# One stage for the mixer's closing norm and the output projection

### Which function is being tuned?

```python
    # rwkv7_mixer, after the recurrence
    y = ys.transpose(1, 0, 2, 3)
    mu = jnp.mean(y, axis=-1, keepdims=True)
    var = jnp.mean(jnp.square(y - mu), axis=-1, keepdims=True)
    y = ((y - mu) * lax.rsqrt(var + GN_EPS)).reshape(B, S, RWKV_WIDTH)
    y = y * ln_x_w.astype(f32) + ln_x_b.astype(f32)
    bonus = jnp.sum(r_h * k_h * r_k.astype(f32), axis=-1, keepdims=True) * v_h
    y = (y + bonus.reshape(B, S, RWKV_WIDTH)) * g
    ...
    # first_block
        x = x + jnp.concatenate([y_dsa.astype(x.dtype), y_rwkv], axis=-1) @ w_out[l]
    ...
    # second_block: the modulation, whose 2048 x 12288 product is spread over earlier stages
        mod = c_act @ w_ada[l] + b_ada[l]
```

### What was edited?

The stage `rw` ends with the recurrence. The norm moves into the stage `wout`, as one block with the product. The product's chunks follow `ORDER_OUT`: first those of the first two column blocks that need only rows from sparse attention (chunks 0 to 3), then the others; the transposes of the normed rows stand before the fourth chunk. `w_out` uses ring slots 0 to 3; slots 4 to 7 hold eight modulation chunks, whose products stand behind each of the first eight chunks. The square of the norm moves to ScalarE. `gate` and `kk` live in what becomes `x1`, so x is loaded after the transposes; v and the bonus get buffers of their own.

```diff
+            self.product(pe, j, ring.buf[:, j % RING]).then_inc(ring.free[j % RING], 1)
         self.used += n
+
+    def product(self, pe, j, tile):
+        part, k = divmod(j, KT)
+        for b in range(4):
+            mm = self.chip.nc.tensor.matmul(self.bank(part)[32 * b:32 * b + 32], self.c(k), tile[:, b],
+                                            start=(k == 0), stop=(k == KT - 1))
+        return mm
...
         cur = st.sb("cur", [P, T, CUR])
-        sig_w, rate, gate, kk = (st.sb(n, [P, T, AW]) for n in ("sig_w", "rate", "gate", "kk"))
-        pool_ = st.sb("pool", [P, 8 * 2048])
+        sig_w, rate = (st.sb(n, [P, T, AW]) for n in ("sig_w", "rate"))
+        kk, gate = (x1[:, t].rearrange("p (t n) -> p t n", t=T) for t in range(T))
+        pool_ = st.sb("pool", [P, 7 * 2048])
         state = st.sb("state", [P, 2, Q * RN])
         masks = st.sb("masks", [P, HG0 - RW0])
-        bonus, norm, stat, newton = (st.sb(n, [P, T, RH]) for n in ("bonus", "norm", "stat", "newton"))
+        norm, stat, newton = (st.sb(n, [P, T, RH]) for n in ("norm", "stat", "newton"))
         lam = st.sb("lam", [P, Q, 2 * T])
         mask = lambda n: masks[:, COL[n][0] - RW0:COL[n][0] - RW0 + H]
-        part = lambda i, n=1: pool_[:, 2048 * i:2048 * (i + n)]
+        place = (0, 1, None, 2, 3, 4, 5, 6)
+        part = lambda i, n=1: vt[:] if i == 2 else pool_[:, 2048 * place[i]:2048 * (place[i] + n)]
...
+ORDER_OUT = [(0, 0), (0, 1), (1, 0), (1, 1), (0, 2), (0, 3), (1, 2), (1, 3)] + [(b, c) for b in (2, 3) for c in range(KC)]
+
+
+def mix_output(chip, mixT, x1, vt, bonus, ada, weights, next_weights):
+
...
+    body, turns_at, spare = len(ORDER_OUT), 3, 8
...
+    pair = lambda b: slice((b % 2) * T, (b % 2) * T + T)
+    last = lambda b: max(j for j, at in enumerate(ORDER_OUT) if at[0] == b)
+    spare_slot = lambda n: FEW + n % FEW
+    ada.end(72)
+    with Stage(chip, "wout") as st:
+        split = Split(st, ring, mixT, body, slots=FEW)
+        lnr = st.sb("lnr", [P, 2, AW])
+        norm, stat, newton = (st.sb(n, [P, T, RH]) for n in ("norm", "stat", "newton"))
+        x_in, left, rows_in, dve, centred, squared, asked, rooted, ready, turned, moved = (
+            st.sem(n) for n in ("x_in", "left", "rows_in", "dve", "centred", "squared", "asked", "rooted", "ready",
+                                "turned", "moved"))
         with nc.Block() as block:
             @block.sync
             def _(sp):
                 sp.dma_start(lnr[:, 0], row(d["ln_x_w"])).then_inc(rows_in, 16)
                 sp.dma_start(lnr[:, 1], row(d["ln_x_b"])).then_inc(rows_in, 16)
-                ada.load(sp, 80)
-                ada.end(80)
-                chip.ring.first(sp, next_weights)
+                for j in range(body):
+                    b, c = ORDER_OUT[j]
+                    if j == spare:
+                        sp.wait_ge(turned, 4)
+                        sp.dma_start(x1[:], d["x"][0].rearrange("(t p) n -> p t n", p=P)).then_inc(x_in, 16)
+                    ring.load(sp, j % FEW, weights(0, b * KC + c), ring.loads[j % FEW] + j // FEW + 1)
+                    if j < spare:
+                        s = spare_slot(j)
+                        ring.load(sp, s, ada.source(0, j), ring.loads[s] + j // FEW + 1)
+                for s in range(RING):
+                    ring.loads[s] += (body if s < FEW else spare) // FEW
+                ada.loaded += spare
+                for s in (4, 5, 6, 7, 0, 1, 2, 3):
+                    ring.load(sp, s, next_weights(0, s), ring.loads[s] + 1)
+                    ring.loads[s] += 1
+
+            @block.tensor
+            def _(pe):
+                def turn_rows():
+                    pe.wait_ge(ready, 1)
+                    for g in range(4):
+                        if g == 3:
+                            pe.wait_ge(moved, 1)
+                        for q in range(4):
+                            kt, t = 2 * g + q // T, q % T
+                            mm = nc.tensor.transpose(bank[:, 4 + g % 3, q * P:(q + 1) * P], sq[:, t, kt * P:(kt + 1) * P],
+                                                     chip.c("ident"))
+                        mm.then_inc(turned, 1)
+
+                ada.use(pe, 8)
+                split.begin_tensor(pe)
+                for j in range(body):
+                    b, c = ORDER_OUT[j]
+                    if j == turns_at:
+                        turn_rows()
+                    if c == 0 and b >= 2:
+                        pe.wait_ge(left, b - 1)
+                    split.use(pe, j, 0, lambda t, b=b: bank[:, pair(b).start + t], split.parts,
+                              c * KC, c == 0, c == KC - 1)
+                    if j < spare:
+                        s = spare_slot(j)
+                        pe.wait_ge(ring.full[s], 16 * (ring.uses[s] + j // FEW + 1))
+                        ada.product(pe, ada.used + j, ring.buf[:, s]).then_inc(ring.free[s], 1)
+
+            @block.scalar
+            def _(sc):
+                hi = lambda first, end: split.chunks(split.hi, sc, 0, first, end)
+                for q in range(2):
+                    split.part_hi(q)
+                sc.wait_ge(centred, 1)
+                nc.scalar.activation(sq, y, ACT.Square).then_inc(squared, 1)
+                hi(0, 1)
+                root(nc, stat[:], norm[:], asked, rooted)
+                hi(1, 5)
+                for g in range(4):
+                    sc.wait_ge(turned, g + 1)
+                    nc.scalar.copy(mixT[:, NH + 2 * g:NH + 2 * g + 2],
+                                   bank[:, 4 + g % 3].rearrange("p (k s) -> p k s", k=2)).then_inc(moved, 1)
+                for q in range(2, KC):
+                    sc.wait_ge(moved, 2 * (q - 1))
+                    split.part_hi(q)
+                hi(5, spare + 3)
+                s = spare_slot(spare - 1)
+                sc.wait_ge(ring.free[s], ring.uses[s] + spare // FEW + 1)
+                ada.row_out(sc)
+                hi(spare + 3, body)
 
             @block.vector
             def _(ve):
                 step = Steps(ve, dve)
+                lo = lambda first, end: split.chunks(split.lo, ve, 0, first, end)
+
+                def leave(b):
+                    split.done(ve, last(b))
+                    n = slice(b * NB, (b + 1) * NB)
+                    nc.vector.tensor_tensor(x1[:, :, n], x1[:, :, n], bank[:, pair(b)], ALU.add).then_inc(left, 1)
+
                 step(nc.vector.tensor_reduce(stat[:], heads(y), AX.X, ALU.add))
                 step(nc.vector.tensor_scalar(stat[:], stat[:], 1.0 / RN, None, ALU.mult))
-                step(nc.vector.tensor_tensor(heads(y), heads(y), over(stat[:], 3, RN), ALU.subtract))
-                step(nc.vector.tensor_tensor(sq[:], y, y, ALU.mult))
-                step(nc.vector.tensor_reduce(stat[:], heads(sq[:]), AX.X, ALU.add))
+                nc.vector.tensor_tensor(heads(y), heads(y), over(stat[:], 3, RN), ALU.subtract).then_inc(centred, 1)
+                split.part_lo(ve, 0)
+                ve.wait_ge(squared, 1)
+                step(nc.vector.tensor_reduce(stat[:], heads(sq), AX.X, ALU.add))
                 step(nc.vector.tensor_scalar(stat[:], stat[:], 1.0 / RN, 64e-5, ALU.mult, ALU.add))
-                inverse_root(nc, step, stat[:], norm[:], newton[:], asked, rooted)
-                step(nc.vector.tensor_tensor(heads(v), heads(v), over(bonus[:], 3, RN), ALU.mult))
+                ve.sem_inc(asked, 1)
+                lo(0, 1)
+                split.part_lo(ve, 1)
+                ve.wait_ge(rooted, 1)
+                step(nc.vector.reciprocal(norm[:], norm[:]))
+                step(nc.vector.tensor_tensor(newton[:], norm[:], norm[:], ALU.mult))
+                step(nc.vector.tensor_tensor(newton[:], newton[:], stat[:], ALU.mult))
+                step(nc.vector.tensor_scalar(newton[:], newton[:], -0.5, 1.5, ALU.mult, ALU.add))
+                step(nc.vector.tensor_tensor(norm[:], norm[:], newton[:], ALU.mult))
                 step(nc.vector.tensor_tensor(heads(y), heads(y), over(norm[:], 3, RN), ALU.mult))
+                lo(1, 2)
                 ve.wait_ge(rows_in, 32)
                 step(nc.vector.tensor_tensor(y, y, over(lnr[:, 0], 1, T), ALU.mult))
                 step(nc.vector.tensor_tensor(y, y, over(lnr[:, 1], 1, T), ALU.add))
+                lo(2, 3)
+                step(nc.vector.tensor_tensor(heads(v), heads(v), over(bonus[:], 3, RN), ALU.mult))
                 step(nc.vector.tensor_tensor(y, y, v, ALU.add))
-                step(nc.vector.tensor_tensor(sq[:], y, gate[:], ALU.mult))
-                ve.sem_inc(ready, 1)
...
+                nc.vector.tensor_tensor(sq, y, gate, ALU.mult).then_inc(ready, 1)
+                lo(3, 5)
+                for q in range(2, KC):
+                    split.part_lo(ve, q)
+                for j in range(5, body + 2):
+                    if j < body:
+                        lo(j, j + 1)
+                    if j - 2 in [last(b) for b in range(D // NB)]:
```

(29 more changed lines are left out.)

### What did one profiled run look like?

One profiled execution on the slowest core, in us unless ns is written; L12 is line 12 of the kernel. 1 busy time (PEld: TensorE's weight loads), 2 busy tenths in 40 slices (PEclk: granted clock), 3 DMA queues, 4 the chain that ended last, 5 costly groups with the idle time before them and its releaser, 6 DMA issues. The chain is left out here.

```text
span 3274.9 us, 43838 instructions
## 1 busy us (share of the span) xinstructions
PE 3084.1 (94%) x17864; PEld 2449.0 (75%) x17864; DVE 2071.6 (63%) x2333; ACT 1512.8 (46%) x1821; POOL 20.0 (1%) x10
## 2 busy tenths in 40 slices
PE   8999978978899999999899988999998999999997
PEld 7888855956787676666688867777776788888885
DVE  4557546355868778785548857665576566555565
ACT  4345422233656556574444464455444344444443
POOL 0000002000000000000000000000000000000000
PEclk9999979989999999999999999999999999999998
DMA  7989877086978778794476653475665555555552
GB/s 269 332 270 336 270 241 291 25 312 224 341 263 315 265 279 321 245 334 152 140 234 219 219 175 124 167 248 170 238 226 204 205 181 190 183 189 184 187 184 73
DMA packets 358322, 739.09 MB, mean 226 GB/s; under 512 B 19978, under 2 KB 118423, under 8 KB 344584
## 3 DMA queue, kind: packets, MB, share of 16 engines
q1 hardware_dynamic: 342916, 711.64, 63.1%
q10 hardware_dynamic: 15236, 25.06, 2.1%
HBM read 710.00 MB, written 26.65 MB: 225 GB/s over the span
## 5 line engine op out<-in xcount | busy, mean ns | idle before, releaser
L286 DVE TENSOR_TENSOR moe_w_lo<-ring,moe_w_hi 128x1024 fp32r<-128x1024 f32 x384 | 463.9, 1222 | 173.3 <-ACT moe_w_hi L276 164.3
L286 DVE TENSOR_TENSOR mx_w_lo<-ring,mx_w_hi 128x1024 fp32r<-128x1024 f32 (+1 forms) x288 | 347.5, 1210 | 306.7 <-ACT mx_w_hi L276 301.8
L276 ACT CAST moe_w_hi<-ring 128x1024 fp32r<-128x1024 f32 x384 | 402.3, 1049 | 283.0 <-PE psum L302 280.0
L276 ACT CAST mx_w_hi<-ring 128x1024 fp32r<-128x1024 f32 (+1 forms) x288 | 297.5, 1038 | 446.2 <-PE psum L302 433.9
L286 DVE TENSOR_TENSOR mlp_w_lo<-ring,mlp_w_hi 128x1024 fp32r<-128x1024 f32 x256 | 313.5, 1225 | 293.5 <-ACT mlp_w_hi L276 292.3
L276 ACT CAST mlp_w_hi<-ring 128x1024 fp32r<-128x1024 f32 x256 | 268.6, 1050 | 417.9 <-PE psum L302 417.9
L302 PE MATMUL psum<-mx_w_hi,mx_a_hi 128*128 128x496 f32 (+1 forms) x1024 | 406.2, 397 | 7.3 <-DVE mx_w_lo L286 4.8
L302 PE MATMUL psum<-mx_w_lo,mx_a_hi 128*128 128x496 f32 (+1 forms) x1024 | 398.4, 389 | 0.0
L302 PE MATMUL psum<-mx_w_hi,mx_a_lo 128*128 128x496 f32 (+1 forms) x1024 | 398.2, 389 | 0.0
L286 DVE TENSOR_TENSOR in_w_lo<-ring,in_w_hi 128x628 fp32r<-128x628 f32 x192 | 155.1, 813 | 186.2 <-ACT in_w_hi L276 184.6
L302 PE MATMUL psum<-in_w_hi,in_a_hi 128*128 128x314 f32 x768 | 244.2, 318 | 1.8 <-DVE in_w_lo L286 1.2
(11 more groups left out here) (600 smaller groups left out, 5592.9 us busy)
## 6 DMA issues: line engine op xcount, KB each, us to landing
ring<-in_w_ada SPq DMA_DIRECT2D x72, 1024.0 KB, 8.2
ring<-in_w_e_gate SPq DMA_DIRECT2D x64, 1024.0 KB, 5.4
ring<-in_w_e_up SPq DMA_DIRECT2D x64, 1024.0 KB, 6.2
ring<-in_w_e_down SPq DMA_DIRECT2D x64, 1024.0 KB, 5.2
ring<-in_w_up SPq DMA_DIRECT2D x64, 1024.0 KB, 5.2
ring<-in_w_down SPq DMA_DIRECT2D x64, 1024.0 KB, 5.1
ring<-in_w_in SPq DMA_DIRECT2D x64, 992.0 KB, 5.1
ring<-in_w_in SPq DMA_DIRECT2D x96, 628.0 KB, 5.5
```

The source lines that it names most:

```text
L276: self.nc.scalar.copy(self.w[0][:, self._half(j, half), :, 0:cols], self.view[:, slot, ks, 0:cols]).then_inc(self.hi_done, 1)
L286: self.nc.vector.tensor_tensor(self.w[1][:, q, :, 0:cols], self.view[:, j % self.slots, ks, 0:cols], self.w[0][:, q, :, 0:cols].bitcast(F3 ...
```

### How long did it take before?

| what | value |
|---|---|
| time, median of 3 runs (range) | 3279.97 us (3274.84 to 3280.93) |
| time of the profiled execution / its span | 3276.7 us / 3274.9 us |
| granted TensorE clock, mean | 0.976 |
| TensorE matmul busy | 3084.1 us (94%) |
| VectorE / ScalarE busy | 2071.6 us (63%) / 1512.8 us (46%) |
| DMA moved, mean | 739.09 MB, 226 GB/s |
| chunks of `w_ada` from issue to landing, 640 to 800 us, median | 9.3 us |
| chunks of `w_out` from issue to landing, median | 10.5 us |
| x (2 MB) from issue to landing | 16.5 us |

### Did it help?

The kernel now needs 0.53% less time.

The changed kernel takes 3261.2 us (median of 5 runs, 3257.07 to 3265.49) against 3276.92 us before (median of 5, 3274.84 to 3280.93). The ratio is 0.9947, 95% interval 0.9935 to 0.9959: about 17 us faster, 13 to 21 by the interval. The profiled executions' spans are 3255.2 us and 3274.9 us.

What follows compares the result with a forecast made beforehand. The prediction took VectorE's norm chain, then TensorE in the product, as the bound. The product starting 25.9 us earlier, less 9 us given back, made about 17 us faster: 3263 us, range 3254 to 3272.

Steps and rivals of the forecast that it cites:

- the overlap: Half of the product, needing only sparse attention's rows, runs on TensorE beside VectorE's norm chain; about 17 us gained.
- 25.9 us that the product starts earlier: Between recurrence and product: the product should begin near 663.2 us instead of 689.1.
- 9 us given back inside the product: Inside the product: modulation products, transposes, a wait for the norm and more semaphores to clear cost about 9 us.
- The start of the product: Merged stage from about 652.4 us; eight modulation products, first chunk's landing and split; product near 663.2 us.
- the stage boundary: Its 3.97 us do not vanish but now stand between the recurrence and the norm.
- VectorE's chain as what holds the stretch: From 648.8 to 674.05 us VectorE's 128x2048 passes run while TensorE has only the 16 modulation products.
- The modulation products inside the product: The other eight modulation products, moved into the product, cost at most 7.07 us, about half at full clock.
- The transposes and the wait for the norm: Inside the product: transposes up to 3.68 us; gated rows at about 686, some 2 us after TensorE's three chunks.
- The way to slower: Four slots instead of eight: weights about 2.5 us late at each of twelve chunks, 30 us lost, 3293 us.
- The half clock at the product's start: The slow-clock start of the product stays; no size given.

### Why the prediction came out right, and which of its steps did not

The main cause is the overlap. In the kernel before, no part of the product ran until the normed rows were turned; in the changed kernel TensorE does three of the sixteen chunks while VectorE makes the norm. With the transposes put back ahead of the first chunk and all else left as changed, the kernel took 3277.55 us, a ratio of 0.9999 (0.9987 to 1.0011) to the kernel before, where the changed kernel has 0.9947. The prediction named this mechanism, and its 3263 us lie 2 us from the 3261.2 us measured. It counted from 3279.97 us, the median of three runs of the kernel before; the median of five is 3276.92, so the medians are 15.7 us apart.

The total is closer than its terms, and that is in part luck. It was made of 25.9 us that the product starts earlier, less 9 us given back inside the product: 16.9 us. In the traces, the stretch from the norm's first pass to the last addition to x shrinks by 18.1 us (131.06 to 112.94): the product starts 28.5 us earlier after the norm's first pass (11.8 us instead of 40.3), and 10.4 us are given back. The two errors, 2.6 and 1.4 us, partly cancel.

- **The start of the product** was put at 663.2 us and is 659.73. The step that failed is the stage boundary. The prediction read ScalarE's 3.97 us of idle time as a price of the boundary, and placed it between the recurrence and the norm. The changed kernel goes from the recurrence's last copy to the merged stage in 0.28 us. The 3.97 us were a wait for the queue that issues the loads: behind eight modulation loads, with the DMA engines full, the eight issues stretched over 26.06 us, up to 7.7 us each, and the last ended at 685.10, just ahead of the next stage's start at 685.5. With the weights loaded during the norm in the kernel before, the same boundary took 0.28 us. From the stage's start to the product the prediction allowed 10.8 us, and it took 11.8: the first chunk of weights landed 8.0 us after its issue, and its split waited for that.
- **VectorE's chain as what holds the stretch** was only part of the truth. The kernel before reaches its transposes at 677.26 us, 3.2 us after the norm is done at 674.05, because TensorE still waits for the last modulation chunks to land, and does the last one at half clock. With eight of the sixteen left out and the output weights loaded in their place, the product began 6.8 us earlier relative to the norm's start, the stretch was 8.6 us shorter, and the kernel took 3268.66 us (ratio 0.9973). That is about half of the change's gain, and the change spends it again: about 9.8 us for the eight modulation products moved into the product. So with the transposes put back, the product began 5.8 us earlier after the norm's start than before the change and lasted 6.7 us longer; the overlap on top of that shortened the stretch by 19.0 us (131.98 to 112.94).
- **The modulation products inside the product** were mis-sized. The prediction allowed at most 7.07 us for eight and about half at full clock. The first eight, from which it took the 7.07 us, already ran at a granted clock of 1.00, so there was nothing to halve, and between chunks a product costs 1.22 us instead of 0.88: 9.8 us for eight, estimated from the five chunks behind the transposes (6.68 us each) and the eight without (5.46). Without the eight products the stretch is 6.5 us shorter and not 9.8: ahead of the transposes TensorE then waits 2.18 us for the norm, and it idles a further 1.2 us between the three chunks there (busy 13.34 of 14.50 us).
- **The transposes and the wait for the norm** were taken too high: 1.99 us at full clock where 3.68 at half clock was the bound, and no wait where some 2 us were expected. The gated rows are ready at 681.51 us, 0.5 us before TensorE comes to them. With three passes (6.9 us) of the norm left out, the ratio was 0.9946. That the square moved to ScalarE at the same time was not run alone; it may be what keeps the norm off the path.
- **Together** these lengthen the product from 779.86 - 689.11 = 90.8 us to 760.90 - 659.73 = 101.2, that is 10.4 us given back where 9 were forecast. The 9.8 and 1.99 us make 11.8; where the other 1.4 us come off was not traced.
- **The way to slower**, weights that land late in four slots instead of eight, did not come about: TensorE never waits for them once the product has begun, and is busy in 43.66 of the last 43.70 us.

The half clock at the product's start stayed, as forecast: 5.1 us at 0.51, where the kernel before has 5.3 us at 0.50.

### What carries over to other kernels?

When a product's input comes from two sources, order its chunks so that those of the source that is ready run while the other is still made; what that is worth is bounded by the chunks that fit beside the other source's chain (here three, 22.3 us with their modulation products), and work that was hidden there and now has to run elsewhere comes off it (here eight modulation products, about 9.8 us). Before an idle gap at a stage's edge is called the price of the edge, look at the load-issuing queue in the same window: if its last issue ends where the gap ends, the gap may be a wait for that issue, and earlier loads may remove it (here it fell from 3.97 to 0.28 us). A price read from a row goes with the granted clock of that row's own window.

### What did the runs show of the hardware?

A load's issue is not always cheap. In the kernel before, the third output weight load was issued with seven 1 MB loads under way and took 7.7 us to issue, and each after it 2.4 to 2.6 us, at a DMA share of 1.02 to 1.05; as the stage can't end before its issues do, all engines wait. Full DMA engines alone don't do it: in the changed kernel the share was 1.04 as well when this load was issued, with three loads under way.

```profile
667.81 0.38 SPq L175 DMA_DIRECT2D ring<-in_w_out  x1
```

Nor does the number of loads alone: eight modulation loads were issued in 0.33 us each before the first of them had landed. What fills the queue the runs don't show. The Trainium skill, "DMA: Bandwidth & Descriptors", section "Issuing engines are not separate DMA queues", says that the time to initiate a DMA is usually small relative to the DMA itself. The trace agrees for the issues of 0.38 us (in the changed kernel a load took 9.4 us in the median from issue to landing) and disagrees in the stretch of slow issues: their median of 2.55 us is as long as 1 MB takes at the 406 GB/s moved there.

After the longer pauses TensorE ran at half clock (1.2 GHz), and what came first paid for it. In the changed kernel that was the product's start, after 4.5 us without matmuls. With the transposes put back ahead of the first chunk it was the transposes, after 23.98 us, and the product behind them ran almost wholly at full clock:

```profile
680.80:684.50 3.70, 3.66 (x17) 3.67 (x18) 0.00 (x0) 1.75 (x3) 0.00 (x0) 0.50 0.00 0
684.50:782.00 97.50, 97.09 (x449) 72.53 (x447) 40.35 (x34) 32.32 (x32) 0.00 (x0) 1.00 0.72 270
```

In the run without the modulation products inside the product, the transposes came after a wait of 2.18 us and ran at full clock (1.99 us). The kernel before paid twice: at the end of the norm, in its last two modulation products (1.94 us each instead of 1.06) and its transposes (3.68 us), and again, after 8 us without matmuls, for 5.3 us of its product.
